# Reordering the job, bank and slot schedule of a decoder block on eight cores

## The diff under test

In each head V jobs 3 to 7 stand between K and Q jobs instead of mostly at the end. Attention users from job 3 on may use bank 4 as a fourth bank of the ring, and each takes the bank that was used longest ago; all sums of the normalisation now share bank 3. The gate scores come at the last job, the selection on VectorE at unit 0, over 12 query tiles instead of 16, with its buffers in `sq_pair` instead of `rs3`; the two mask transposes come at units 3 and 10. In the recurrence the four decay transposes (`EX` to `kd_tm`) wait for the exponential alone, and the query products are a part of their own (`T_A`), as is the copy of the decay (`T_KM`); other slots are shifted. The assumed cost of a unit is 0.7 instead of 0.66. In the start the loads of Wf and Wk are issued first, x tiles from 6 on wait until Wk is in, and ScalarE copies `hT` ahead of the square of a later tile.

```diff
+C_U = 0.7
...
-T_EU = 5
+T_EU = 3
...
-T_ZL = 8
+T_ZL = 7
...
-T_G = 9
-T_V = 11
-T_SM = 11
+T_G = 10
+T_V = 12
+T_SM = 10
...
-T_S1 = 12
-T_S2 = 13
-T_ST = 14
-T_VT = 16
-T_SG = 16
+T_S1 = 10
+T_S2 = 12
+T_ST = 13
+T_VT = 15
+T_SG = 18
...
-T_KD = 21
-T_AT = 22
-T_SN = 24
+T_KD = 20
+T_AT = 23
+T_SN = 23
...
-T_CA = 26
-T_O = 30
-T_SQ = 31
-T_NS = 32
+T_CA = 24
+T_O = 28
+T_SQ = 29
+T_NS = 31
...
-T_M1 = 36
-T_OH = 37
+T_M1 = 38
+T_OH = 40
+T_KM = 21
+T_A = 22
...
     UNITS = [(s_, n) for s_ in range(8) for n in range(2 * s_ + 2)]
-    JOBS = [("k", 0), ("v", 0), ("k", 1), ("v", 1), ("q", 0), ("k", 2), ("v", 2), ("k", 3), ("v", 3), ("q", 1),
-            ("k", 4), ("k", 5), ("q", 2), ("k", 6), ("k", 7), ("q", 3), ("v", 4), ("v", 5), ("v", 6), ("v", 7)]
-    JOB_COST = {"k": 1.95, "q": 1.95, "v": 1.8, "u": 0.66, "n": 0.6}
+    JOBS = [("k", 0), ("v", 0), ("k", 1), ("v", 1), ("q", 0), ("k", 2), ("v", 2), ("k", 3), ("q", 1), ("v", 3),
+            ("k", 4), ("v", 4), ("k", 5), ("q", 2), ("v", 5), ("k", 6), ("k", 7), ("q", 3), ("v", 6), ("v", 7)]
+    JOB_COST = {"k": 1.95, "q": 1.95, "v": 1.8, "u": C_U, "n": 0.6}
     KQ_BEFORE = [sum(1 for kind, _ in JOBS[:x] if kind != "v") for x in range(20)]
...
     FIRST = [s_ * (s_ + 1) for s_ in range(8)]
+    MASK_TR = {3: 0, 10: 1}
     EVAC_AT = {FIRST[s_] + PVLAG: s_ - 1 for s_ in range(1, 8)}
...
-
-    users = []
+    def pv_units(x):
+
+        return [x - PVLAG] if x >= PVLAG else []
+
+
+
+    users, FOUR = [], set()
     for h_, kind, x_ in ITEMS:
...
                 users.append(("tr", 8 * h_ + TR_AT[x_]))
-            if x_ == 10:
-                users.append(("mt", h_))
+            if x_ in MASK_TR:
+                users.append(("mt", 2 * h_ + MASK_TR[x_]))
         else:
             users.append((kind, 20 * h_ + x_))
+            if x_ >= 3:
+                FOUR.add(users[-1])
             if x_ == 2 and h_ > 0:
...
     users.append(("tr", 63))
-    RB = {u_: i_ % 3 for i_, u_ in enumerate(users)}
+    RB, LAST, seen = {}, {}, {0: None, 1: None, 2: None, 4: None}
+    for i_, u_ in enumerate(users):
+        banks = [k_ for k_ in seen if k_ < 3 or u_ in FOUR]
+        RB[u_] = min(banks, key=lambda k_: (users.index(seen[k_]) if seen[k_] else -1, k_))
+        LAST[u_] = seen[RB[u_]]
+        seen[RB[u_]] = u_
...
     def pe_attn(pe):
-        occ = []
-
         def ring(kind, i):
-            r = len(occ)
-            if r >= 3:
-                k0, i0 = occ[r - 3]
+            if LAST[(kind, i)]:
+                k0, i0 = LAST[(kind, i)]
                 if k0 in ("k", "q"):
...
         def sums(n):
-            h, q = n // 12, n % 12
             pe.wait_ge(S["kq_sq"], n + 1)
-            if q < 2:
-                if h > 0:
-                    pe.wait_ge(S["a_tm"], 8 * h - 1 + q)
-            else:
-                pe.wait_ge(S["kq_ln"], n - 1)
-            pe.matmul(PS[3 + n % 2][:], ones_bf[:], sq3[n % 2], start=True, stop=True).then_inc(S["kq_ones"], 1)
+            if n >= 1:
+                pe.wait_ge(S["kq_ln"], n)
+            if n >= 12 and n % 12 == 0:
+                pe.wait_ge(S["a_tm"], 8 * (n // 12) - 1)
+            pe.matmul(PS[3][:], ones_bf[:], sq3[n % 2], start=True, stop=True).then_inc(S["kq_ones"], 1)
...
         def masks(h, half):
-            bank = 4 if half == 0 else ring("mt", h)
+            bank = ring("mt", 2 * h + half)
             pe.wait_ge(S["g_m0"], 2 * h + half + 1)
-            for i in range(8):
-                mm = pe.transpose(out=psb(bank)[0:16, i * 128:(i + 1) * 128], in_=m0[:, 8 * half + i, :],
+            for i in range(4) if half == 0 else range(8):
+                mm = pe.transpose(out=psb(bank)[0:16, i * 128:(i + 1) * 128], in_=m0[:, 4 + 4 * half + i, :],
                                   identity=ident[:])
...
-                pe.wait_ge(S["v_out"], 8 * h + 8)
...
-            if ui == 2:
-                pe.wait_ge(S["g_mT"], 2 * h + 1)
+            if ui == 0:
+                pe.wait_ge(S["v_out"], 8 * h + 8)
+                pe.wait_ge(S["g_gm"], h + 1)
...
                 qk(h, x)
-                if x >= PVLAG:
-                    pv(h, x - PVLAG)
+                for u in pv_units(x):
+                    pv(h, u)
                 if x in TR_AT:
                     tr(8 * h + TR_AT[x])
-                if x == 10:
-                    masks(h, 1)
+                if x in MASK_TR:
+                    masks(h, MASK_TR[x])
             else:
...
                     tr(8 * h - 1)
-                if x == 17:
+                if x == 19:
                     gates(h)
-                if x == 19:
-                    masks(h, 0)
             if pend:
...
         if k >= 0:
-            pe.wait_ge(S["h_qe"], k + 1)
+            pe.wait_ge(S["h_ex"], k + 1)
             if k >= 1:
...
             for i in range(4):
-                pe.transpose(out=psb(7)[:, i * 128:(i + 1) * 128], in_=EX[:, i * 128:(i + 1) * 128], identity=ident[:])
+                t = pe.transpose(out=psb(7)[:, i * 128:(i + 1) * 128], in_=EX[:, i * 128:(i + 1) * 128],
+                                 identity=ident[:])
+            t.then_inc(S["h_kd"], 1)
+        k = grp(j, s_, T_A)
+        if k >= 0:
+            pe.wait_ge(S["h_qe"], k + 1)
+            pe.wait_ge(S["h_kdm"], k + 1)
             for c in range(2):
...
-            act.activation(out=rs3[n % 2], in_=PS[3 + n % 2][:], func=AF.Ln, scale=1.0 / DH,
+            if n >= 2:
+                act.wait_ge(S["kq_out"], n - 1)
+            act.activation(out=rs3[n % 2], in_=PS[3][:], func=AF.Ln, scale=1.0 / DH,
...
+                if x >= LAG:
+                    ti = x - LAG
+                    act.wait_ge(S["n_tr"], ti + 1)
+                    act.activation(out=hT[:, :, ti * 128:(ti + 1) * 128],
+                                   in_=psb(RB[("n", ti)])[:, 0:1024].rearrange("p (k t) -> p k t", k=8),
+                                   func=AF.Copy).then_inc(S["n_hT"], 1)
...
-                if x >= LAG:
-                    ti = x - LAG
-                    act.wait_ge(S["n_tr"], ti + 1)
-                    act.activation(out=hT[:, :, ti * 128:(ti + 1) * 128],
-                                   in_=psb(RB[("n", ti)])[:, 0:1024].rearrange("p (k t) -> p k t", k=8),
-                                   func=AF.Copy).then_inc(S["n_hT"], 1)
...
-                if x == 0:
-                    act.wait_ge(S["g_m0"], 2 * h + 2)
...
             for half in range(2):
-                a = 8 * half
-                for i in range(8):
-                    dve.max(out=top8[:, a + i, :], in_=gm[:, a + i, :]).then_inc(S["g_top"], 1)
-                dve.wait_ge(S["g_top"], 16 * h + a + 8)
-                dve.tensor_tensor(out=gm[:, a:a + 8, :], in0=gm[:, a:a + 8, :],
-                                  in1=top8[:, a:a + 8, 2:3].broadcast_to([128, 8, 16]),
+                a, w = 4 + 4 * half, 4 + 4 * half
+                for i in range(a, a + w):
+                    dve.max(out=top8[:, i, :], in_=gm[:, i, :]).then_inc(S["g_top"], 1)
+                dve.wait_ge(S["g_top"], 12 * h + 4 + 8 * half)
+                dve.tensor_tensor(out=gm[:, a:a + w, :], in0=gm[:, a:a + w, :],
+                                  in1=top8[:, a:a + w, 2:3].broadcast_to([128, w, 16]),
                                   op=ALU.is_ge).then_inc(S["g_sel"], 1)
                 dve.wait_ge(S["g_sel"], 2 * h + half + 1)
-                dve.scalar_tensor_tensor(out=m0[:, a:a + 8, :], in0=vm[:, a:a + 8, :], scalar=0.0,
-                                         in1=gm[:, a:a + 8, :], op0=ALU.is_ge, op1=ALU.mult).then_inc(S["g_m0"], 1)
+                dve.scalar_tensor_tensor(out=m0[:, a:a + w, :], in0=vm[:, a:a + w, :], scalar=0.0,
+                                         in1=gm[:, a:a + w, :], op0=ALU.is_ge, op1=ALU.mult).then_inc(S["g_m0"], 1)
         def mask_copy(h, half):
-            bank = 4 if half == 0 else RB[("mt", h)]
+            w = 512 + 512 * half
+            dve.wait_ge(S["g_m0"], 2 * h + 2)
             dve.wait_ge(S["g_mtr"], 2 * h + half + 1)
...
                 dve.wait_ge(S["mk_out"], 16 * (6 * h + 2))
-            dve.tensor_copy(out=mask_out, in_=psb(bank)[0:16, 0:1024]).then_inc(S["g_mT"], 1)
+            dve.tensor_copy(out=mask_out[:, 0:w], in_=psb(RB[("mt", 2 * h + half)])[0:16, 0:w]).then_inc(S["g_mT"], 1)
...
                     att_copy(8 * h + COPY_AT[x])
-                if x == 11:
-                    mask_copy(h, 1)
+                if x == 0:
+                    select(h)
+                if x - 1 in MASK_TR:
+                    mask_copy(h, MASK_TR[x - 1])
             else:
...
                                       op0=ALU.subtract).then_inc(S["bt"], 1)
-                if x == 18:
-                    select(h)
-                if x == 19:
-                    mask_copy(h, 0)
             if pend:
...
                                      op1=ALU.mult).then_inc(S["h_m1"], 1)
+        k = grp(j, s_, T_KM)
+        if k >= 0:
```

(40 more changed lines are left out.)

## The program it belongs to

```python
D_MODEL = 1024; BATCH = 4; SEQ = 4096; HG_HEADS = AT_HEADS = 8; AT_DH = 128
HG_CHUNK = 64; MOBA_BLOCK = 256; MOBA_TOPK = 3; Q_CHUNK = 16; D_FF = 2816
...
def hgrn2_mix(q, f_logit, i, g, lb, out_gain):
    ...
    f = lb + (1.0 - lb) * jax.nn.sigmoid(z)
    log_f = jnp.log(f)
    k = (1.0 - lb) * jax.nn.sigmoid(-z)
    ...
    def step(state, inp):
        q_, k_, v_, lf_ = inp
        b = jnp.cumsum(lf_, axis=2)
        o_inter = jnp.einsum('bhtk,bhkv->bhtv', q_ * jnp.exp(b), state)
        diff = b[:, :, :, None, :] - b[:, :, None, :, :]
        decay = jnp.exp(jnp.where(causal[:, :, None], diff, -jnp.inf))
        attn = jnp.einsum('bhtk,bhsk,bhtsk->bhts', q_, k_, decay)
        o = o_inter + jnp.einsum('bhts,bhsv->bhtv', attn, v_)
        b_last = b[:, :, -1:, :]
        k_dec = k_ * jnp.exp(b_last - b)
        new_state = (jnp.exp(b_last[:, :, 0, :])[..., None] * state
                     + jnp.einsum('bhsk,bhsv->bhkv', k_dec, v_))
        return new_state, o
    ...
    o = rmsnorm(o, out_gain) * jax.nn.silu(g.astype(f32).reshape(B, S, HG_HEADS, HG_DV))

def moba_attention(q, k, v, rel_table):
    ...
    kmean = jnp.mean(kb.astype(f32), axis=3)
    ...
    def one_chunk(c):
        ...
        gate = jnp.einsum('bhqd,bhnd->bhqn', qc.astype(f32), kmean)
        gate = jnp.where(jnp.arange(NB) < cur, gate, -jnp.inf)
        _, sel = lax.top_k(gate, topk)
        ...   # softmax over the own block (causal) and the three selected past blocks
        ...

def reference(x, ...):
    h = rmsnorm(x, attn_norm_g[l])
    proj = h @ w_in[l]
    hq, hf, hi, hg, aq, ak, av, gl = jnp.split(proj, IN_SPLITS, axis=-1)
    y_hg = hgrn2_mix(hq, hf, hi, hg, lb_all[l], hg_out_norm_g[l]) @ w_branch_hg[l]
    qh = rmsnorm(aq.reshape(B, S, AT_HEADS, AT_DH), q_norm_g[l]).transpose(0, 2, 1, 3)
    kh = rmsnorm(ak.reshape(B, S, AT_HEADS, AT_DH), k_norm_g[l]).transpose(0, 2, 1, 3)
    vh = av.reshape(B, S, AT_HEADS, AT_DH).transpose(0, 2, 1, 3)
    att = moba_attention(qh, kh, vh, rel_bias_table)
    y_at = att.transpose(0, 2, 1, 3).reshape(B, S, AT_WIDTH) @ w_branch_attn[l]
    gates = jax.nn.sigmoid(gl.reshape(B, S, N_BRANCH, D))
    merged = gates[:, :, 0, :] * y_hg + gates[:, :, 1, :] * y_at
    x = x + merged @ w_out[l]
    h2 = rmsnorm(x, ffn_norm_g[l])
    x = x + (jax.nn.silu(h2 @ w_ffn_gate[l]) * (h2 @ w_ffn_up[l])) @ w_ffn_down[l]
```

## The kernel as it stood

| | |
|---|---|
| time, median of 3 (lowest to highest) | 2054.62 us (2049.41 to 2054.69) |
| the profiled execution: its time, its span on the slowest core | 2057.92 us, 2056.4 us |
| PE busy (matmul) | 1825.2 us, 89% |
| PEld busy (weight load) | 1157.6 us, 56% |
| DVE busy | 1114.9 us, 54% |
| ACT busy | 1022.7 us, 50% |
| POOL busy | 465.5 us, 23% |
| PE busy from 1400 us to the end | 645.62 of 656 us |

### Profiler output for the unedited kernel

One profiled execution on the slowest core, in us unless ns is written; L12 is line 12 of the kernel. 1 busy time (PEld: TensorE's weight loads), 2 busy tenths in 40 slices (PEclk: granted clock), 3 DMA queues, 4 the chain that ended last, 5 costly groups with the idle time before them and its releaser, 6 DMA issues.

```text
span 2056.4 us, 45324 instructions; the slowest of 8 cores (2036.8 to 2056.4 us)
## 1 busy us (share of the span) xinstructions
PE 1825.2 (89%) x15456; PEld 1157.6 (56%) x15456; DVE 1114.9 (54%) x2604; ACT 1022.7 (50%) x1996; POOL 465.5 (23%) x661
## 2 busy tenths in 40 slices
PE   2768888888888898888888888899999999999999
PEld 1446757757657667667667567444444444444444
DVE  2566767756767767768668578222236334444111
ACT  3776767766767767768668578211125111111000
POOL 3332312312212322322222223223331111110000
PEclk9889999999999999999999999899999999999999
DMA  9312403303403312323223123434449378430333
GB/s 205 114 62 50 70 2 59 61 1 59 60 1 65 55 15 64 43 28 65 28 35 67 19 39 71 71 35 41 42 99 271 38 90 98 42 39 4 103 113 102
DMA packets 199741, 129.66 MB, mean 63 GB/s; under 512 B 143872, under 2 KB 181856, under 8 KB 199520
## 3 DMA queue, kind: packets, MB, share of 16 engines
q0 software_dynamic: 143984, 42.48, 20.5%
q1 hardware_dynamic: 55536, 84.30, 14.4%
HBM read 152.19 MB, written 17.02 MB: 82 GB/s over the span
## 4 chain that ended last, share of the span: by engine, by line
PE 64%; DVE 10%; issue 10%; ACT 9%; DMA 5%; POOL 1%; DVEq 0%; ACTq 0%; SPq 0%; POOLq 0%
PE ps L1346 7%; PE ps L1351 7%; PE ps L1370 7%; PE ps L588 4%; PE ps L437 4%; PE ps L464 4%; PE ps L526 3%; PE ps L1169 3%; PE ps L1173 3%; PE ps L1182 3%; PE ps L1177 3%; PE ps L636 2%; PE ps L443 2%; ACT arena L712 2%; PE ps L492 2%
## 5 line engine op out<-in xcount | busy, mean ns | idle before, releaser
L712 ACT ACTIVATE arena<-ps 128x512 bf16<-128x512 f32 (+1 forms) x560 | 310.3, 594 | 95.9 <-PE ps L500 73.2
L526 PE MATMUL ps<-arena 128*128 128x129 bf16 x2240 | 220.8, 223 | 8.7 <-DVE arena L860 8.2
L860 DVE TENSOR_TENSOR arena<-arena 128x512 bf16<-128x512 bf16 x480 | 206.1, 453 | 28.5 <-ACT arena L712 20.9
L1048 POOL TENSOR_SCALAR arena<-arena 128x128 bf16<-128x128 f32 x256 | 112.5, 455 | 401.4 <-DVE arena L935 342.5
L492 PE MATMUL ps<-arena 128*128 128x256 bf16 x576 | 157.2, 273 | 39.4 <-ACT arena L712 18.0
L526 PEld LDWEIGHTS ps<-arena 128*128 128x128 bf16 x2240 | 168.3, 99 | 28.5 <-issue 13.6
L1380 ACT ACTIVATE arena<-ps 128x512 f32<-128x512 f32 x88 | 52.4, 597 | 248.9 <-PE ps L1346 248.9
L1346 PE MATMUL ps<-hT,arena 128*128 128x512 bf16 x704 | 168.0, 382 | 3.3 <-DVE ohgT L1391 3.3
L1351 PE MATMUL ps<-hT,arena 128*128 128x512 bf16 x704 | 167.5, 381 | 0.0
L588 PE MATMUL ps<-hT,arena 128*128 128x512 bf16 x512 | 150.5, 398 | 18.6 <-DMA arena<-w_in 17.7
L437 PE MATMUL ps<-hT,arena 128*128 128x512 bf16 x512 | 128.4, 396 | 24.3 <-ACT hT L698 14.3
(11 more groups left out here) (188 smaller groups left out, 3552.6 us busy)
## 6 DMA issues: line engine op xcount, KB each, us to landing
arena<-mask_d SPq DMA_DIRECT2D x240, 128.0 KB, 3.3
arena<-w_in POOLq DMA_DIRECT2D x72, 256.0 KB, 7.2
attT<-x_seq SPq DMA_DIRECT2D x16, 512.0 KB, 4.8
ohgT<-x_seq SPq DMA_DIRECT2D x16, 512.0 KB, 4.4
hT<-x_seq SPq DMA_DIRECT2D x16, 512.0 KB, 9.9
out<-hT SPq DMA_DIRECT2D x16, 512.0 KB, 8.6
hT<-out SPq DMA_DIRECT2D x32, 256.0 KB, 2.7
out<-hT SPq DMA_DIRECT2D x32, 256.0 KB, 2.0
```

The source lines that it names most:

```text
L526: mm = pe.matmul(O[:, qi * 130:qi * 130 + 129], P[:, c:c + 128], Vaug[:, 2 * n + r_, 0:129], start=(n == 0 and r_ == 0 and qi == 0), stop= ...
L712: act.activation(out=PT[u % 6][:, 0:w], in_=PS[RB[("u", u)]][:, 0:w], func=AF.Exp).then_inc(S["a_exp"], 1)
L860: dve.tensor_tensor(out=P, in0=P, in1=mask_in[:, c % NCHUNK, i % 2, :].unsqueeze(1).broadcast_to([128, 2, 256]), op=ALU.mult).then_inc(S[" ...
```

## A guess before measuring

The prediction took TensorE to set the pace before about 1300 us, with about a tenth waiting. Its terms, 18 + 6 + 8 - 8 = 24 us gained, took 2054.6 to 2030 us, range 2006 to 2050 us.

## Measured

New time over old: 0.958, so faster.

The changed kernel takes 0.958 of the time before (95% interval 0.9545 to 0.9616): 1968.7 us against 2054.6 us, a gain of 86 us.

The account below looks back on a forecast made before the run.

Parts of the forecast that it names:

- The recurrence, 6 us: In the heads, decay transposes waited 13.0 us for VectorE's query product; waiting only for the exponential returns about half, 6 us.
- The jobs, 18 us: In the heads' jobs, TensorE waited 36.9 us for VectorE's K/Q normalisation; fourth bank and new order save about half, 18 us.
- The start, 8 us: At the kernel's start, Wf should come some 15 us earlier, but the V job needs Wv; 8 us gained.
- The masks, -8 us: In the eight heads, less time for mask write and broadcast before the first masked product; 1 us lost a head, 8 in all.

## Review

### Why the prediction was wrong

The main cause of the 86 us is the recurrence: its decay transposes and copy taken out of the round trip with the query products, and its other parts moved in the slot table, many of them further behind their inputs. With only these put back, the kernel took 2048.9 us, 0.9979 of the time before; without the new job order and the fourth bank, but with the new recurrence, it took 2001.3 us. The prediction gave the recurrence 6 us.

Below, "seven heads" is the stretch from the scaling of the mean keys in the first head (the first mark) to that in the eighth: 1031.7 us before, 947.5 us after. The jobs are the projections at the start of a head, the units its attention steps.

The prediction added terms: 18 us from the jobs, 6 from the recurrence, 8 from the start, less 8 for the masks.

**The recurrence, 6 us: the step that failed.** It was sized by the one wait that TensorE itself showed there, 13.0 us at the transposes for the query product, halved. But ScalarE and VectorE work through one list in order, so a wait at a recurrence part also holds the attention work that stands behind it. An example from the kernel before, ScalarE and then VectorE (start and length in us):

```profile
985.58 1.06 ACT L712 ACTIVATE arena<-ps 128x512 bf16<-128x512 f32 x2
986.98 0.60 ACT L712 ACTIVATE arena<-ps 128x512 bf16<-128x512 f32 x1 [0.34 <-PE ps L500]
```

```profile
989.55 0.42 DVE L924 COPY arena<-ps 128x512 bf16<-128x512 bf16 x1 [2.46 <-PE ps L602]
...
990.22 0.75 DVE L860 TENSOR_TENSOR arena<-arena 128x512 bf16<-128x512 bf16 x2
```

The two mask products of the attention (L860) had their exponentials (L712) at 986.64 and 987.58 us, but VectorE stood idle for 2.46 us at the copy ahead of them (L924), for TensorE's products, and began the first only at 990.22 us. (The Trainium skill, page "PSUM — Partial Sum Buffer", section "Engine vs sequencer instructions", says that the queues of ScalarE, VectorE and GpSimd are strictly first in, first out; the trace agrees, since the first mask product began 3.6 us after its exponential was done, behind the copy.) In seven heads before, VectorE stood 66.5 us at the copy of the decay for the products, 22.1 us at the product with the norm, 21.4 us at the query product, and ScalarE 28.0 us at the recurrence's large exponential. None of this was in the sum. After, the wait for the products was 18.9 us, and that of ScalarE at this exponential was gone. How much of these waits reached TensorE is not measured; the runs give only what the parts are worth as wholes.

The other slots were named in passing and given no gain. With the split kept and they put back the kernel took 2038.8 us, with them kept and the split undone 2018.9 us (one execution, with the products one slot closer to the query product than before), against 2048.9 with both undone and 1968.7 with both in place: the split alone gave 10 us, the slots alone 30, both together 80. With only the front slots put back it took 2006.1 us, with only the back ones 2003.8 us.

What the back slots do can be seen in the trace: with them put back, TensorE waited 27.7 us for the square ahead of the norm sum, VectorE 36.4 us for the norm and 32.5 us for the state products, and seven heads took 981.9 us instead of 947.5. In the changed kernel these waits were nothing, 0.2 and 13.8 us. That these three waits make up the whole 35 us is not shown, since none was put back by itself. For the front slots it stays open which of the ten matters. One candidate fell: with the staging for the exponential one slot later the kernel took 1974.7 us, 6 us more and not told from nothing. The front slots put back cost most among the units (594 us for eight unit stretches against 566, average of the cores; jobs 459 against 453), and the traces show that ScalarE's wait for attention scores, 93.6 us in seven heads before, was 49.5 after, and 107.2 with the front slots put back. Not all distances grew: ScalarE stands in the changed kernel 26.0 us at the gate's exponential and 21.0 us at the first exponential of a group, both now in a slot where their input is not ready. The ten front slots, these two among them, are still worth 37 us together; what these two cost was not run apart.

**The jobs, 18 us: the right mechanism, too small beside the new recurrence and nearly lost without it.** The waits for the normalisation that the term rests on fell from 45 us in seven heads to 8 us, nearly all of them and not half. With three banks instead of four the kernel took 1993.1 us, 24 more, with the old job order 1977.0, 8 more, and with both 2001.3, 33 more. But with the old recurrence all parts but the recurrence brought 4 us together. There too the waits for the normalisation fell, to some 12 us, and the seven job stretches took 476 us instead of 515; but the eight unit stretches took 620 us instead of 582. TensorE waited there 30.7 us instead of 11.5 for the query product, in seven heads. The sum of the prediction had no place for such a shift. Whether the old recurrence alone made it, or also the unit cost of 0.7, which was changed with the rest and never put back alone, stays open. So the terms could not be added: 4 us without the new recurrence and 51 us without bank and order are parts of a gain of 86.

**The start, 8 us: the right cause, about half the size as far as can be seen.** The recurrence's forget weights did let TensorE begin 14.5 us earlier. Then it waited 11.3 us for the query weights and 27.7 us in all for normalised tiles (15.5 before), and the last tile was written to hT from 158.6 us on instead of 160.5. The first mark does not show what is left, as the new job order puts two more V jobs ahead of it. With the old job order and the new recurrence it came at 166.0 us (four banks) and 167.9 us (three banks) on the average of the cores, against 171.3 before: 5 and 3 us. TensorE was busy 104.68 us up to the mark and not 98.00, but a part of that is the clock, granted at 0.83 and not 0.88: the same 64 matmuls of the first K jobs took 24.7 us instead of 20.4. The start was not run by itself, and the cores differ by up to 9 us in this mark.

**The masks, -8 us: did not come.** VectorE's wait for the broadcast masks rose from 6.5 us in seven heads to 11.7, but TensorE's wait for masked products fell from 5.8 us to under 1. The masks were not run by themselves.

**Left out: the clock.** The same matmuls of seven heads took 904.05 us before and 880.30 after, 24 of the 84 us, with the granted clock at 0.98 and 1.00. Two hundredths of 904 us are 18 us (an estimate, as the clock is known to two places), so the clock explains most of it. In the kernel before, in a job stage, PE was busy 6.40 of 9 us, and the next stretch was granted 0.81, between the two levels of 1.2 and 2.4 GHz:

```profile
410.00:419.00 9.00, 6.40 (x82) 4.92 (x79) 4.37 (x10) 6.55 (x16) 1.35 (x2) 1.00 0.01 2
419.00:428.00 9.00, 8.26 (x55) 4.28 (x56) 3.31 (x8) 2.33 (x4) 1.41 (x4) 0.81 0.01 2
```

One more stretch of this job stage was granted 0.81 (455 to 464 us, PE busy 6.33 us), and before it PE had been busy 8.15 us, so these rows give no rule. In a job stage of the kernel after, from 520 to 583 us, every stretch was granted 1.00, and this is the one in which PE was least busy:

```profile
556.00:565.00 9.00, 8.06 (x73) 4.72 (x71) 4.63 (x12) 5.12 (x9) 2.14 (x5) 1.00 0.00 1
```

On these two cores, then, 0.4 us of busy time went with each microsecond of idle time (23.7 over 60.5), and a sum of waits alone would have been too small even with the right waits.

### What to carry to other kernels

Where several engines walk one fixed list in order, size a change of slots by the waits of every engine at the moved parts, not by those of the busiest one: a part that waits for its input holds everything emitted after it on its engine. Do not add up named waits as if each were a gain; ask for each what the engine would wait for next, and try the parts together, since one of them may be worth 10 us alone and 50 beside another, as the split was here. And try the distance between producer and consumer part by part: the seven back slots together were worth 35 us here, one slot at another place nothing that could be told from noise.

### What the runs showed of the hardware

The granted clock of TensorE fell for short stretches inside a stage in which TensorE was 88% busy on average (904.05 of 1031.7 us), down to 0.81 over 9 us. In the seven heads of the kernel before it averaged 0.98, and nearly the same number of matmuls took 24 us more than in the kernel after at 1.00. This had not been counted as a part of the gain.
